# A decoder block on eight cores: the first norm of a tile moved beside an earlier down product, on rows of x of its own

### What is the reference?

```python
h = x
h = h + 0.5 * swiglu(rmsnorm(h, ffn1_norm), w1, w3, w2)        # D_FF = 2816
proj = rmsnorm(h, mix_norm) @ w_in                             # 512 pooled + q, k, v, g of 512 each
a = pool_mixer(u_pool, pool_w, pool_scale)                     # trailing means over 2, 4, 8, 16 tokens
b = retention(q, k, v, g, ret_norm)                            # 4 heads of 128, chunks of 128 tokens
h = h + concatenate([a, b]) @ w_out
h = h + 0.5 * swiglu(rmsnorm(h, ffn2_norm), w1b, w3b, w2b)
return rmsnorm(h, final_norm)

def swiglu(x, w1, w3, w2):
    return (silu(x @ w1) * (x @ w3)) @ w2
```

### What was edited?

The first norm of tile i+2 now stands beside the second FFN's down product of tile i, instead of inside the projections of tile i+1 (only tile 1's norm stays in the projections, of tile 0). It reads its rows of x from `xs`, two pieces of 128 rows that lie in the memory of `qkT`, which is free between the retention of one tile and the projections of the next. Pieces 0 and 1 are loaded at block 10 of "a2", pieces 2 and 3 at the last block of "b2", each behind the norm that has read the piece before. The residual buffer `h` gets its rows of x by a second load, at block 4 of "a1", and the first addition of the down product waits for it. The four stores of y stand together at block 9 of the next projections.

```diff
+        xs = qkT[:].rearrange("p a b c -> p (a b c)").bitcast(F32).rearrange("p (r d) -> p r d", r=2)
+        xs_sem = [sem("xs0"), sem("xs1")]
 # TensorE
             for i in range(last):
-                projections(i, True)
+                projections(i, i == 0)
...
                         down(i, 1, dh, tt)
+                        if dh == 0 and tt == 1:
+                            e.wait_ge(s_silu, (a_idx(i, 1) + 1) * NF)
+                            tr(n1_idx(i + 2), 0, 0)
+                        if dh == 0 and tt == 2:
+                            e.wait_ge(s_act, (a_idx(i, 1) + 1) * NF)
+                            tr(n1_idx(i + 2), 1, 0)
+                        if dh == 1 and tt < 2:
+                            tr(n1_idx(i + 2), 2 + tt, 0)
 # ScalarE (VectorE alike)
             def norm1(ti, tt):
-                e.wait_ge(x_sem[ti % 2][tt], 16 * (ti // 2 + 1))
-                norm(n1_idx(ti), ti % 2, tt)
+                if ti < 2:
+                    e.wait_ge(x_sem[ti][tt], 16)
+                    norm(n1_idx(ti), hbuf[ti][:, tt, :], tt)
+                else:
+                    e.wait_ge(xs_sem[tt % 2], 16 * (2 * (ti - 2) + tt // 2 + 1))
+                    norm(n1_idx(ti), xs[:, tt % 2, :], tt)
...
                 if c == 0 and ti > 0:
                     e.wait_ge(s_o, ti * 4)
+                    e.wait_ge(s_xnb, 4 * n1_idx(min(ti + 1, last)) + 4)
                 e.activation(out=qkT[:, c, :, :].rearrange("p a b -> p (a b)"),
...
+                norm1(i + 2, 0)
+                norm1(i + 2, 1)
+                evict_T(xnT, n1_idx(i + 2), 0, 0)
+                norm1(i + 2, 2)
+                norm1(i + 2, 3)
+                evict_T(xnT, n1_idx(i + 2), 2, 0)
                 for tt in range(NTT):
                     final_norm(i, tt)
 # VectorE
             def add_down(ti, ff, dh, tt):
                 hb = ti % 2
+                if ti >= 2 and ff == 0 and dh == 0:
+                    e.wait_ge(x_sem[hb][tt], 16 * (ti // 2 + 1))
...
-                for tt in range(NTT):
-                    add_down(i, 1, 0, tt)
+                norm1(i + 2, 0)
+                norm1(i + 2, 1)
+                add_down(i, 1, 0, 0)
+                add_down(i, 1, 0, 1)
+                add_down(i, 1, 0, 2)
+                evict_T(xnT, n1_idx(i + 2), 1, 0)
+                add_down(i, 1, 0, 3)
+                norm1(i + 2, 2)
+                norm1(i + 2, 3)
                 add_down(i, 1, 1, 0)
                 add_down(i, 1, 1, 1)
+                evict_T(xnT, n1_idx(i + 2), 3, 0)
                 final_norm(i, 0)
 # SyncE
+            def load_xs(ti, tt):
+                e.wait_ge(s_o, 4 * (ti - 1))
+                if ti > 2 or tt >= 2:
+                    e.wait_ge(s_xnb, 4 * n1_idx(ti) + tt - 1 if tt >= 2 else 4 * n1_idx(ti - 1) + tt + 3)
+                r0 = ti * T + tt * 128
+                e.dma_start(out=xs[:, tt % 2, :], in_=x[r0:r0 + 128, :]).then_inc(xs_sem[tt % 2], 16)
...
-                if st == "in" and 1 <= ti < last:
-                    if k == 4:
-                        store_y(ti - 1, 0)
-                        load_x(ti + 1, 0)
-                        store_y(ti - 1, 1)
-                        load_x(ti + 1, 1)
-                    if k == 6:
-                        store_y(ti - 1, 2)
-                        store_y(ti - 1, 3)
-                    if k == 8:
-                        load_x(ti + 1, 2)
-                        load_x(ti + 1, 3)
+                if st == "a2" and ti < last - 1 and k == 10:
+                    load_xs(ti + 2, 0)
+                    load_xs(ti + 2, 1)
+                if st == "b2" and ti < last - 1 and k == NG - 1:
+                    load_xs(ti + 2, 2)
+                    load_xs(ti + 2, 3)
+                if st == "in" and 1 <= ti < last and k == 9:
+                    for tt in range(NTT):
+                        store_y(ti - 1, tt)
+                if st == "a1" and ti >= 2 and k == 4:
+                    for tt in range(NTT):
+                        load_x(ti, tt)
```

More of the change, by code:

```diff
@@ L643, in scalar_program, with norm @@
         def scalar_program(e):
-            def norm(n, hb, tt):
+            def norm(n, src, tt):
                 i = 4 * n + tt
@@ L648, in norm @@
                     e.wait_ge(s_rstd, i - 3)
-                e.activation(out=xnb[:, tt, :], in_=hbuf[hb][:, tt, :], func=AF.Square,
+                e.activation(out=xnb[:, tt, :], in_=src, func=AF.Square,
                              accum_out=ssq[:, tt:tt + 1]).then_inc(s_sq, 1)
@@ L655, in norm1 @@
             def norm1(ti, tt):
-                e.wait_ge(x_sem[ti % 2][tt], 16 * (ti // 2 + 1))
-                norm(n1_idx(ti), ti % 2, tt)
+                if ti < 2:
[4 more added lines that the diff above has]
+                    norm(n1_idx(ti), xs[:, tt % 2, :], tt)
             def norm_mix(ti, tt):
                 e.wait_ge(s_h, h_done("b1", ti, 1, tt))
-                norm(nm_idx(ti), ti % 2, tt)
+                norm(nm_idx(ti), hbuf[ti % 2][:, tt, :], tt)
             def norm2(ti, tt):
                 e.wait_ge(s_h, h_done("wo", ti, 1, tt))
-                norm(n2_idx(ti), ti % 2, tt)
+                norm(n2_idx(ti), hbuf[ti % 2][:, tt, :], tt)
             def final_norm(ti, tt):
@@ L889, in vector_program, with norm @@
         def vector_program(e):
-            def norm(n, hb, tt, gi):
+            def norm(n, src, tt, gi):
                 i = 4 * n + tt
@@ L896, in norm @@
                 e.wait_ge(s_rstd, i + 1)
-                e.scalar_tensor_tensor(out=xnb[:, tt, :], in0=hbuf[hb][:, tt, :], scalar=rstd[:, tt:tt + 1],
+                e.scalar_tensor_tensor(out=xnb[:, tt, :], in0=src, scalar=rstd[:, tt:tt + 1],
                                        in1=gain_t[gi][:], op0=ALU.mult, op1=ALU.mult).then_inc(s_xnb, 1)
             def norm1(ti, tt):
-                e.wait_ge(x_sem[ti % 2][tt], 16 * (ti // 2 + 1))
-                norm(n1_idx(ti), ti % 2, tt, 0)
+                if ti < 2:
+                    e.wait_ge(x_sem[ti][tt], 16)
+                    norm(n1_idx(ti), hbuf[ti][:, tt, :], tt, 0)
+                else:
+                    e.wait_ge(xs_sem[tt % 2], 16 * (2 * (ti - 2) + tt // 2 + 1))
+                    norm(n1_idx(ti), xs[:, tt % 2, :], tt, 0)
             def norm_mix(ti, tt):
                 e.wait_ge(s_h, h_done("b1", ti, 1, tt))
-                norm(nm_idx(ti), ti % 2, tt, 1)
+                norm(nm_idx(ti), hbuf[ti % 2][:, tt, :], tt, 1)
             def norm2(ti, tt):
                 e.wait_ge(s_h, h_done("wo", ti, 1, tt))
-                norm(n2_idx(ti), ti % 2, tt, 2)
+                norm(n2_idx(ti), hbuf[ti % 2][:, tt, :], tt, 2)
             def final_norm(ti, tt):
```

### Where does the old version spend its time?

How to read it: one execution, slowest core, us unless ns; L and a number is a source line. 1 busy time by engine, 2 the same in 40 slices (tenths; PEclk the granted TensorE clock), 3 DMA queues, 4 the chain that set the end, 5 groups by cost and what they waited for, 6 DMA issues and landing times.

```text
span 2459.4 us, 36080 instructions; the slowest of 8 cores (2435.4 to 2459.4 us)
## 1 busy us (share of the span) xinstructions
PE 2357.0 (96%) x12188; PEld 1118.4 (45%) x12188; DVE 805.0 (33%) x1301; ACT 794.4 (32%) x1521; POOL 349.1 (14%) x481
## 2 busy tenths in 40 slices
PE   6989999879999799998999999999999999999998
PEld 3345444334444344444444454444544444444443
DVE  2144321422323323234232342315332162352322
ACT  2136221252311442215322262214522155235221
POOL 2142111411112201123000220003000040030000
PEclk9999999989999899999999999999999999999999
DMA  9969999989799886988769765686445374454372
GB/s 205 168 109 185 191 150 168 160 192 177 136 179 185 218 177 132 205 176 248 182 137 225 183 204 152 163 204 221 139 125 172 116 236 146 130 156 139 112 223 86
DMA packets 119407, 418.74 MB, mean 170 GB/s; under 512 B 13760, under 2 KB 17984, under 8 KB 119232
## 3 DMA queue, kind: packets, MB, share of 16 engines
q0 software_dynamic: 41136, 147.38, 38.6%
q1 hardware_dynamic: 76800, 266.37, 34.2%
q10 hardware_dynamic: 1296, 2.69, 0.5%
HBM read 505.03 MB, written 58.72 MB: 229 GB/s over the span
## 4 chain that ended last, share of the span: by engine, by line
PE 87%; DMA 9%; DVE 2%; issue 2%; ACT 0%; SPq 0%; DVEq 0%; ACTq 0%; POOLq 0%
PE ps L313 48%; PE ps L324 23%; PE ps L336 7%; PE ps L543 4%; DMA y<-h 4%; DMA h<-x 2%; DMA ring<-wf 2%; PE ps L295 2%; DVE R L980 0%; PE ps L448 0%; DVE xnb L897 0%; DVE R L982 0%; PE ps L466 0%; PE ps L429 0%; PE ps L450 0%
## 5 line engine op out<-in xcount | busy, mean ns | idle before, releaser
L313 PE MATMUL ps<-xnT,ring 128*128 128x512 bf16 x5632 | 1242.3, 380 | 1.1 <-DVE xnT L926 1.1
L313 PEld LDWEIGHTS ps<-xnT,ring 128*128 128x128 bf16 x5632 | 547.6, 98 | 643.9 <-issue 5.2
L324 PE MATMUL ps<-ring,actT 128*128 128x512 bf16 x2816 | 624.6, 382 | 11.1 <-DMA ring<-wf 11.1
L934 DVE TENSOR_TENSOR actT<-silu,ps 128x512 bf16<-128x512 f32 x352 | 241.9, 687 | 977.1 <-PE ps L313 859.2
L324 PEld LDWEIGHTS ps<-ring,actT 128*128 128x128 bf16 x2816 | 276.0, 99 | 342.1 <-issue 23.7
L689 ACT ACTIVATE silu<-ps 128x512 f32<-128x512 f32 x352 | 210.7, 599 | 676.5 <-PE ps L313 667.3
L1170 POOL DMA_DIRECT2D ring<-wf x280 | 149.0, 538 | 1278.6 <-PE ps L313 750.8
L336 PE MATMUL ps<-ring,xmT 128*128 128x512 bf16 x1280 | 301.7, 388 | 13.3 <-DMA ring<-scr 13.1
L940 DVE SCALAR_TENSOR_TENSOR h<-ps,h 128x512 f32<-128x512 f32 x128 | 88.5, 691 | 455.6 <-PE ps L324 455.6
L649 ACT ACTIVATE xnb<-h 128x1024 bf16<-128x1024 f32 x96 | 101.8, 1061 | 344.9 <-DVE h L940 103.2
L336 PEld LDWEIGHTS ps<-ring,xmT 128*128 128x128 bf16 x1280 | 123.9, 100 | 150.5 <-issue 24.8
(11 more groups left out here) (72 smaller groups left out, 1126.7 us busy)
## 6 DMA issues: line engine op xcount, KB each, us to landing
ring<-scr SPq DMA_DIRECT2D x360, 512.0 KB, 5.1
ring<-wf POOLq DMA_DIRECT2D x280, 512.0 KB, 16.4
scr<-ring SPq DMA_DIRECT2D x80, 512.0 KB, 9.7
h<-x SPq DMA_DIRECT2D x32, 512.0 KB, 8.8
y<-h SPq DMA_DIRECT2D x32, 512.0 KB, 8.6
gain<-gains ACTq DMA_DIRECT2D x4, 512.0 KB, 11.0
rope<-c_rope SPq DMA_DIRECT2D x8, 256.0 KB, 5.5
bands<-c_bands POOLq DMA_DIRECT2D x1, 384.0 KB, 23.2
```

The costliest lines, as they stand in the source:

```text
L313: r = e.matmul(out=psum[2 * (f % 2) + half][:], lhsT=w[:, half, kc, :], rhs=xnT[:, kc, :], start=(kc == 0), stop=(kc == KC - 1))
L324: r = e.matmul(out=psum[4 + tt][:], lhsT=actT[:, f, tt * 128:(tt + 1) * 128], rhs=w[:, m % 4, :], start=(f == 0), stop=(f == NF - 1))
L934: e.tensor_tensor(out=actT[:, f, :], in0=silu_t[f % 2][:], in1=psum[2 * (f % 2) + 1][:], op=ALU.mult).then_inc(s_act, 1)
```

### How long did it take before?

| | before |
|---|---|
| time, median of 3 runs | 2458.79 us (2456.19 to 2760.06) |
| profiled execution: its own time | 2461.0 us |
| span of the profiled core (slowest of 8) | 2459.4 us (cores: 2435.4 to 2459.4) |
| TensorE matmuls busy | 2357.0 us, 96% |
| VectorE busy | 805.0 us, 33% |
| ScalarE busy | 794.4 us, 32% |
| GpSimd busy | 349.1 us, 14% |
| shares of the chain that ended last | PE 87%, DMA 9%, DVE 2%, issue 2% |
| store of y: issue to landing, median | 8.6 us |
| load of x: issue to landing, median | 8.8 us (3.6 to 45.8) |

### What happened to the run time?

The kernel now needs 2.2% less time.

| | before | after |
|---|---|---|
| time, median | 2458.72 us (4 runs) | 2403.89 us (4 runs) |
| ratio, 95% interval | | 0.9779 (0.9764 to 0.9793) |
| profiled execution: time, span of its slowest core | 2461.0, 2459.4 us | 2403.18, 2401.6 us |
| spans of all cores | 2435.4 to 2459.4 us | 2390.2 to 2401.6 us |
| TensorE matmuls busy, slowest core | 2357.0 us, 96% | 2340.7 us, 97% |

By the medians the kernel is 54.8 us faster.

The account below looks back on a forecast made before the run. The prediction took TensorE as the bound, matmuls busy 96% of the span. Gains of 43.4 us early idle, 4 clock and 3 steady tiles made 50 us; less 6 and 10, net 34 us, so 2425 us, range 2402 to 2450.

Parts of the forecast that it names:

- The norm waits for late rows, and TensorE idles 43.4 us more than in steady tiles: Early tiles' projections: first norm waits for x rows loaded behind y's store; removable TensorE idle over a steady tile, 43.4 us.
- The lower clock adds some 4 us: Early tiles' projections: granted clock of 0.89, 0.90 and 0.95 against 1.00 suggests some 4 us more to gain.
- Steady tiles return 1 us each: Projections of steady tiles: with norm and store wait removed, each can return 1 us, 3 in all.
- The second pair of rows lands late, 6 us: Near the down product's start: x rows requested after the first norm may delay the first two or three tiles' transposes, 6 us.
- The second read of x and the caught-up weight stream, 10 us: Same rows read twice at DMA share 0.94 in tile 1, and unpaused TensorE catches up with weights: 10 us taken off.
- the way to the other side: Rival: early pauses let weight casts keep up; without them TensorE stalls on weights, late rows hold the down product: 2465 us.
- The forecast of 34 us: Whole kernel: net gain after costs are taken off the 50 us that can go, giving 2425 us.
- costs of 16 us: Deductions from the gain: 6 us for late second x rows, 10 us for the second read and caught-up weight stream.

### Why the direction and the range held, and which steps were mis-sized

The forecast was 2425 us, range 2402 to 2450. The measured 2403.9 us lies 2 us inside the lower end, and a gain of over 2%, which came (2.2%), had been given a chance of 0.2.

**The main cause.** Before the change, SyncE's queue held, in the projections of the early tiles, a chain of stores of y and loads of x, each load waiting until the store ahead of it had landed. This chain stopped TensorE by two roads. The rows came late for the norm, which stood in the queues of VectorE and ScalarE ahead of work that TensorE needed (35.3 us of waits in the stretch from tile 1 to tile 4). And the weight loads behind the chain went out late (13.1 us of waits). With the norm left in the projections, but reading a constant tile that was always there, no second read and stores and loads at their new places, the kernel took 2409.9 us against 2459.2: 49.3 us, nearly all of the 54.8 that the change brought.

**Both roads have to be closed.** With only the wait for the landing taken from the old kernel it took 2437.2 us, since the last load of x then took 34 us to land and the norm still waited. With only the norm on early rows, with the second read that this needs, and stores and loads where they had been, it took 2437.3 us, since TensorE then waited 36.6 us for weights. Each alone brought 22 us. The two together, stores and loads still at their old places, took 2413.9 us, a gain of 47 us; with these moved too, as in the changed kernel, it was 55. A wait that is removed uncovers the next one.

**"The norm waits for late rows, and TensorE idles 43.4 us more than in steady tiles": the size held, the mechanism in part.** Over the three early tiles the idle time fell from 54.5 to 8.7 us, by 45.8. But the step named only the road through the norm. That road accounts for all 25.4 us of waits in tile 1, for 7.8 in tile 2 and for 2.0 in tile 3; 7.2 and 5.8 us in tiles 2 and 3 were waits for weights read back. The sum came out right because idle time counts every road and the change closed both, which was luck as far as the second goes: for the norm moved alone, which brought 22 us, the same sum would have given its 34.

**"The lower clock adds some 4 us": mis-sized.** From tile 1 to tile 4 the same 4573 matmuls took 888.73 us before and 877.19 after, 11.5 us, with a mean granted clock of 0.97 and 0.99. In tile 1 before, eight matmuls right after a wait of 11.1 us took 3.01 us, and eight of the same kind a little later, 1.89 us:

```profile
488.54 3.01 PE L336 MATMUL ps<-ring,xmT 128*128 128x512 bf16 x8
491.39 0.39 PE L350 MATMUL ps<-ident,qrot 128*128 128x128 bf16 x4
491.61 0.39 PE L350 MATMUL ps<-ident,krot 128*128 128x128 bf16 x4
491.84 0.39 PE L363 MATMUL ps<-v_tok,krot 128*128 128x128 bf16 x4
492.06 1.89 PE L336 MATMUL ps<-ring,xmT 128*128 128x512 bf16 x8
```

So a wait costs its own length and then a stretch below full speed: the granted clock was 0.65 from 488 to 492 us, a mean of its two levels (1.00 is 2.4 GHz, 0.50 is 1.2), and 1.00 from 492 to 494. The Trainium skill, TensorE: Matmul & The Clock Gate, section "Part 1: The HAM clock gate", puts it that the clock is set by how busy the array has been of late. The trace agrees, with the low clock right behind the wait. The 4 us had been set beside granted clocks of 0.89, 0.90 and 0.95 without a working. From the start of each tile's projections to its next long run of gate and up products, tiles 1 to 3 and steady tile 4 before, the trace gives (length, busy time of TensorE's matmuls first, clock third from the end):

```profile
447.00:574.20 127.20, 101.52 (x585) 50.30 (x584) 47.47 (x88) 58.22 (x124) 35.35 (x46) 0.91 0.94 186
775.00:894.06 119.06, 103.77 (x585) 51.45 (x584) 49.08 (x88) 58.22 (x124) 31.90 (x39) 0.91 0.85 199
1087.00:1197.59 110.59, 102.52 (x584) 51.18 (x583) 49.24 (x88) 57.88 (x123) 30.25 (x33) 0.95 0.85 216
1390.50:1490.74 100.24, 98.35 (x584) 49.32 (x583) 50.05 (x88) 57.69 (x124) 27.45 (x26) 1.00 0.67 203
```

With equal numbers of matmuls the three early stages are busy some 12 us longer than three steady ones.

**"Steady tiles return 1 us each": half of it.** They went from 293.2 to 291.0 us, about 2.1 us each, 6 in all: idle time fell from 1.9 to 0.2 us, and the matmuls took 0.5 us less. With the norm reading a constant tile in both places, moving it out of the projections was worth 10.7 us over the whole kernel. That the work itself crowded the projections is thereby shown to be the small part, not the cause.

**"The second pair of rows lands late, 6 us": it did not reach TensorE.** No transpose of the moved norm waits in the trace from tile 1 to tile 4. Beside the second FFN's down product of tile 0 the two loads took 9.2 us at the median on core 1, beside that of tile 1 14.5 and 19.2 us. ScalarE waited 9.0 us in all for rows of the second read over the kernel, 2.7 us at the longest, and the transposes had the slack for that.

**"The second read of x and the caught-up weight stream, 10 us": less.** Waits on cast weights in the three early tiles were 5.5 us before and 6.0 after, though the DMA share rose from 0.90 to 0.93. So the way to the other side, that the early pauses were what let the casts keep up (2465 us), fell with it. Without the second read the kernel took 2399.2 us instead of 2403.9, so all of it costs 4.7 us. DMA share near 1 was read as a queue without room; the stage of tile 1's projections moved 188 GB/s before at a share of 0.94 and 221 GB/s after at 1.01, so the share had not shown a limit on bytes.

**The sum.** On core 1 the three early tiles gave 57.3 us net and the three steady ones 6.4; tile 1 began 3.3 us later, before any changed part of the program had run. That is 60.4 us on this core, from 2459.4 to 2399.0, and 54.8 by the medians of the slowest cores. The forecast of 34 us lay low because costs of 16 us were taken off where 4.7 came, and because the clock and the steady tiles gave two to three times their terms.

**What stays open.** The run with the old places and no wait for the landing took 2413.9 us, 10 us more than the changed kernel. It puts the place of the stores and loads down as costly in itself. The first weight read back took 38 us to land there, with three stores and three loads in flight; with two stores alone the same block took 19.4 us, with two loads alone 12.5 and 19.4, in other kernels. That speaks for the number of transfers in flight rather than their kind; neither was varied by itself. The Trainium skill, DMA: Bandwidth & Descriptors, section "Issuing engines are not separate DMA queues", says that transfers of all issuing engines run on the same 16 DMA engines and interleave. The traces agree: beside GpSimd's casts, stores and loads that block took 12.5 to 38 us, where the median weight read back of the kernel before took 5.1.

### What carries over to other kernels?

Where one in-order queue issues both data and weights, look for a wait on a landing inside it: what stands behind it is late too, and the consumer will be named in another row (here weights, not x). Before pricing a change that removes one road of such a wait, ask what the other road would end at; here either half alone brought 22 us, the two 47, and 55 with the transfers moved as well. Work out lost clock from the busy time of equal numbers of matmuls, not from a look at the granted clock.

### What was not expected of the hardware?

A load of x of 512 KB had a median of 8.8 us to landing over the kernel before. In the early projections, beside the casts and with several stores and loads sent together, one took 34 us once no load waited for a store to land, and a weight read back there took 38 us. In the changed kernel the median load of x into `h` rose to 16.9 us (core 1), and no addition of VectorE that needs these rows waited for one.
